# Two transformer blocks on one core: angles, sums of squares and small products moved

### What does this kernel compute?

```python
def rmsnorm(x, g):
    xf = x.astype(jnp.float32)
    y = xf * lax.rsqrt(jnp.mean(xf * xf, axis=-1, keepdims=True) + EPS)
    return (y * g.astype(jnp.float32)).astype(x.dtype)
...
    cos, sin = rotary_tables(positions, x.dtype)
    h = x
    for i in range(DEPTH):
        hn = rmsnorm(h, norm1[i])
        z = hn @ w_in[i]
        u = z[..., :POOL_WIDTH]
        q, k, v = jnp.split(z[..., POOL_WIDTH:], 3, axis=-1)
        q = apply_partial_rotary(q.reshape(B, S, N_ATTN_HEADS, HEAD_DIM), cos, sin)
...
        pool_out = pool_mixer(u, pool_w[i], pool_scale[i])
        attn_out = dilated_mixer(q, k, v)
        h = h + jnp.concatenate([pool_out, attn_out], axis=-1) @ w_out[i]
        hn = rmsnorm(h, norm2[i])
        h = h + jnp.square(jax.nn.relu(hn @ w_up[i])) @ w_down[i]
        gate = jax.nn.sigmoid(rmsnorm(h, norm3[i]) @ w_gate[i])
        h = h + gate * (p[i] @ w_ple[i])
    return rmsnorm(h, final_norm)
```

### What does the change do?

The angles of the rotary tables are computed by VectorE between the halves of the input, not behind both. Ten of the sums of squares (both of the first norm of layer 0, and those of the second and third norm of both layers) are split by VectorE into a high and a low f32r part, and summed by two f32r products with ones, where one float32 product was. The first sum stands three chunks later in TensorE's order; two squares of the second half are taken and added before the first root; the second half's spreads stand three or two chunks later, and the later two channel mixings two chunks later.

```diff
--- before.py
+++ after.py
@@ -204,7 +204,7 @@
     def put_a(u, *job):
         put(2 * PART_A + u // len(CHUNKS_A), u % len(CHUNKS_A), *job)
 
-    put(3, 4, "stat", 0)
+    put(3, 7, "stat", 0)
     put(5, 4, "stat", 1)
     for hf in range(2):
         put(UP_AT[hf], 7, "stat2", hf)
@@ -220,14 +220,14 @@
             put(m0 + k // KC, k % KC, "step", unit, i)
     for c in range(2):
         for hf in range(2):
-            put(26 + c, 0 + 4 * hf, "pool", c, hf)
+            put(26 + c, 4 * hf + 2 * c, "pool", c, hf)
     put(28, 3, "stat_in", 0)
     put(28, 6, "shares", 0)
     for hf in range(2):
         put(30 + 2 * hf, 0, "turn_w", 0, hf)
-        put(30 + 2 * hf, 4, "spread", 0, hf, 0)
-        put(31 + 2 * hf, 0, "spread", 0, hf, 1)
-        put(31 + 2 * hf, 4, "spread", 0, hf, 2)
+        put(30 + 2 * hf, 7 if hf else 4, "spread", 0, hf, 0)
+        put(31 + 2 * hf, 3 if hf else 0, "spread", 0, hf, 1)
+        put(31 + 2 * hf, 6 if hf else 4, "spread", 0, hf, 2)
     put_a(1, "turn_v", 5, 0)
     put_a(4, "turn_v", 5, 1)
     for i in range(STOPS + LAG):
@@ -440,6 +440,8 @@
     rstd = place("rstd", [P, S])
     at_sumsq = cursor[0]
     sumsq = place("sumsq", [P, S])
+    sum_hi = place("sum_hi", [P, S], F32R, at=at_rstd)
+    sum_lo = place("sum_lo", [P, S], F32R, at=at_sumsq)
     at_ple = cursor[0]
     ple_raw = place("ple_raw", [P, 2, P])
     ple_hi = place("ple_hi", [P, 2, P], F32R)
@@ -450,7 +452,8 @@
     p_raw = place("p_raw", [P, 4, 256])
     s_half = place("s_half", [P, HALF])
     ident = place("ident", [P, P])
-    ones = place("ones", [P, P])
+    ones_r = place("ones_r", [P, P], F32R)
+    ones = ones_r[:].bitcast(F32)
     at_mask = cursor[0]
     mask = place("mask", [P, 2, P])
     pool_bd = place("pool_bd", [P, 2, P])
@@ -596,6 +599,7 @@
     const_step = sem("const_step")
     consts_made = sem("consts_made")
     eps_made = sem("eps_made")
+    ones_set = sem("ones_set")
     w_hi_ready = sem("w_hi_ready")
     w_ready = sem("w_ready")
     ple_hi_ready = sem("ple_hi_ready")
@@ -646,6 +650,8 @@
     table_step = sem("table_step")
     half_free = sem("half_free")
     summed = sem("summed")
+    sum_high = sem("sum_high")
+    sum_ready = sem("sum_ready")
     rstd_ready = sem("rstd_ready")
     source_ready = sem("source_ready")
     roped = sem("roped")
@@ -797,6 +803,10 @@
     def stat_no(l, i, hf):
         return STATS * l + 2 * i + hf
 
+    def split_no(l, i, hf):
+
+        return 4 * l + 2 * (i - 1) + hf + 2 if i else hf
+
     def v_no(l, unit, b):
         return 2 * (UNITS * l + unit) + b
 
@@ -989,7 +999,9 @@
         g.affine_select(out=ident[:], in_=ident[:], compare_op=ALU.not_equal, fill=1.0, base=0, pattern=[[-1, P]], channel_multiplier=1).then_inc(consts_made, 1)
         g.memset(small[:, 0:1], 1e-6).then_inc(const_step, 1)
         const_settled()
-        g.memset(ones[:], 1.0).then_inc(eps_made, 1)
+        g.memset(ones[:], 1.0).then_inc(ones_set, 1)
+        pool.wait_ge(ones_set, 1)
+        g.tensor_tensor(ones_r[:], ones[:], ones[:], ALU.mult).then_inc(eps_made, 1)
         pool.wait_ge(eps_made, 1)
         one = ones[:, 0:1].rearrange("p (a b) -> p a b", a=1)
 
@@ -1310,6 +1322,13 @@
             pe.wait_ge(summed, squares_summed)
             t.matmul(side, ones[:], sumsq[:, half_cols(hf)], start=True, stop=True).then_inc(side_done, 1)
 
+        def sum_split(l, i, hf, *job):
+            cols = half_cols(hf)
+            side_starts(l, *job)
+            pe.wait_ge(sum_ready, split_no(l, i, hf) + 1)
+            t.matmul(side, ones_r[:], sum_hi[:, cols], start=True, stop=False)
+            t.matmul(side, ones_r[:], sum_lo[:, cols], start=False, stop=True).then_inc(side_done, 1)
+
         def turn_v(l, unit, b):
             side_starts(l, "turn_v", unit, b)
             pe.wait_ge(half_free, half_no(l, 4 + 3 * unit, 1) + 1)
@@ -1406,12 +1425,14 @@
                 if at != k:
                     continue
                 kind, args = job[0], job[1:]
-                if kind == "stat":
-                    sum_features(l, args[0], sum_no(l - 1, Y_HN1, 7, args[0]) + 1 if l else KC * (args[0] + 1), *job)
+                if kind == "stat" and l:
+                    sum_features(l, args[0], sum_no(l - 1, Y_HN1, 7, args[0]) + 1, *job)
+                elif kind == "stat":
+                    sum_split(l, 0, args[0], *job)
                 elif kind == "stat2":
-                    sum_features(l, args[0], sum_no(l, Y_HN2, 7, args[0]) + 1, *job)
+                    sum_split(l, 1, args[0], *job)
                 elif kind == "stat3":
-                    sum_features(l, args[0], max(sum_no(l, Y_HN3, i, args[0]) for i in range(KC)) + 1, *job)
+                    sum_split(l, 2, args[0], *job)
                 elif kind == "turn_v":
                     turn_v(l, *args)
                 elif kind == "step":
@@ -1842,9 +1863,9 @@
             square(k, 0, k)
         for k in range(2):
             act.dma_start(h_d[0, k], h[:, k]).then_inc(spilled[k], 16)
-        root(0, 0, "stat", 0)
         for k in range(2):
             square(k, 1, KC + k)
+        root(0, 0, "stat", 0)
         act.wait_ge(table_step, 8)
         a.activation(tables[:, 0], ang[:], ACT.Sin).then_inc(sin_done, 1)
         act.wait_ge(table_step, 10)
@@ -2249,6 +2270,14 @@
                 dve.wait_ge(summed, no)
                 v.tensor_tensor(sumsq[:, cols], squares[y % 2], sumsq[:, cols], ALU.add).then_inc(summed, 1)
 
+        def split_sum(l, i, hf, last):
+
+            cols = half_cols(hf)
+            dve.wait_ge(summed, last + 1)
+            v.tensor_copy(sum_hi[:, cols], sumsq[:, cols]).then_inc(sum_high, 1)
+            dve.wait_ge(sum_high, split_no(l, i, hf) + 1)
+            v.tensor_tensor(sum_lo[:, cols], sumsq[:, cols], sum_hi[:, cols].bitcast(F32), ALU.subtract).then_inc(sum_ready, 1)
+
         def lower(hi, lo, gain, k, hf, no):
             cols = half_cols(hf)
             dve.wait_ge(hi_ready, no + 1)
@@ -2266,8 +2295,13 @@
                     if at >= 0:
                         lower(P_hi, P_lo, gains[:, 0, 0], at, hf, KC * hf + at)
             lower(P_hi, P_lo, gains[:, 0, 0], KC - 1, hf, KC * hf + KC - 1)
+            if hf == 0:
+                angles()
         for k in range(KC):
             add_square(k, 0, k, k)
+        split_sum(0, 0, 0, KC - 1)
+        for k in range(2):
+            add_square(k, 1, KC + k, KC + k)
 
         def invert(l, i, hf):
             cols = half_cols(hf)
@@ -2540,6 +2574,8 @@
                 pair_ended(dve, l, f, hf)
                 y, no = y_no(l, Y_HN3, f, hf), sum_no(l, Y_HN3, f, hf)
                 add_square(f, hf, y, no, first=(f == 0))
+                if f == KC - 1:
+                    split_sum(l, 2, hf, no)
                 lower(Q_hi, Q_lo, gains[:, l, 2], f, hf, source_no(l, HN3, f, hf))
 
         def add_to(l, n, hf, dst, old):
@@ -2547,15 +2583,15 @@
             dve.wait_ge(half_done, no + 1)
             v.tensor_tensor(dst, bank[half_bank_no(no)], old, ALU.add).then_inc(half_free, 1)
 
-        angles()
         for l in range(DEPTH):
             for hf in range(2):
                 invert(l, 0, hf)
                 for n in range(2):
                     take_pool_input(l, n, hf)
                 if l == 0 and hf == 0:
-                    for k in range(KC):
+                    for k in range(2, KC):
                         add_square(k, 1, KC + k, KC + k)
+                    split_sum(0, 0, 1, 2 * KC - 1)
             for hf in range(2):
                 scale_rope(l, hf)
             for n in range(2, PART_A):
@@ -2579,6 +2615,8 @@
                 f, hf = divmod(i, 2)
                 add_square(f, hf, y_no(l, Y_HN2, f, hf), sum_no(l, Y_HN2, f, hf))
                 lower(Q_hi, Q_lo, gains[:, l, 1], f, hf, source_no(l, HN2, f, hf))
+                if f == KC - 1:
+                    split_sum(l, 1, hf, sum_no(l, Y_HN2, f, hf))
 
             for f in range(KC):
                 for hf in range(2):
```

### What did one profiled run look like?

The page is one execution under the profiler, slowest core; times in us unless marked ns, Lnnn a source line. Parts: engine busy times, 40 slices in busy tenths (PEclk is TensorE's granted clock), DMA queues, the critical chain, the costliest instruction groups (busy, mean ns, idle before and its releaser), DMA issues.

```text
span 3146.5 us, 39438 instructions
## 1 busy us (share of the span) xinstructions
PE 3116.4 (99%) x14756; PEld 2515.3 (80%) x14756; DVE 2038.8 (65%) x2749; ACT 978.4 (31%) x1847; POOL 1717.0 (55%) x1544
## 2 busy tenths in 40 slices
PE   8999999999999999999999999999999999999999
PEld 6777888888888888777888888888888776788887
DVE  6656576666665765565676666664768988797323
ACT  4222243333332421232343333332432244402112
POOL 5632465666656456532465655655445533476574
PEclk9999999999999999999999999999999999999999
DMA  5111221111112122112131111112111100011112
GB/s 155 50 45 47 75 62 48 54 54 54 49 54 67 51 89 63 40 41 86 48 55 48 53 54 50 53 54 67 46 47 47 34 28 27 21 50 47 51 55 87
DMA packets 306349, 173.73 MB, mean 55 GB/s; under 512 B 61424, under 2 KB 296944, under 8 KB 306160
## 3 DMA queue, kind: packets, MB, share of 16 engines
q1 hardware_dynamic: 287904, 162.55, 17.8%
q10 hardware_dynamic: 18256, 8.67, 0.9%
HBM read 155.13 MB, written 12.91 MB: 53 GB/s over the span
## 4 chain that ended last, share of the span: by engine, by line
PE 94%; DVE 4%; issue 1%; ACT 1%; DMA 0%; ACTq 0%; DVEq 0%; SPq 0%
PE ring L1261 17%; PE ring L1263 17%; PE ring L1262 17%; PE aux L1261 5%; PE aux L1263 5%; PE aux L1262 5%; PE ring L1523 3%; PE ring L1521 3%; PE ring L1522 3%; PE aux L1521 2%; PE aux L1523 2%; PE aux L1522 2%; PE aux L1341 1%; PE aux L1358 1%; PE aux L1628 1%; PE aux L1602 1%
## 5 line engine op out<-in xcount | busy, mean ns | idle before, releaser
L1010 POOL TENSOR_TENSOR w_hi<-w_raw,ones 128x512 fp32r<-128x512 f32 (+3 forms) x408 | 450.1, 1103 | 877.0 <-PE ring L1263 695.1
L1013 POOL TENSOR_TENSOR w_lo<-w_raw,w_hi 128x512 fp32r<-128x512 f32 (+3 forms) x408 | 535.6, 1313 | 32.0
L1261 PE MATMUL ring<-Q_hi,w_hi 128*128 128x512 f32 x1312 | 519.2, 396 | 0.0
L1263 PE MATMUL ring<-Q_hi,w_lo 128*128 128x512 f32 x1312 | 511.2, 390 | 0.0
L1262 PE MATMUL ring<-Q_lo,w_hi 128*128 128x512 f32 x1312 | 511.1, 390 | 0.0
L1261 PEld LDWEIGHTS ring<-Q_hi,w_hi 128*128 128x128 f32 x1312 | 246.2, 188 | 76.6 <-issue 26.3
L1263 PEld LDWEIGHTS ring<-Q_hi,w_lo 128*128 128x128 f32 x1312 | 246.3, 188 | 52.1
L1262 PEld LDWEIGHTS ring<-Q_lo,w_hi 128*128 128x128 f32 x1312 | 246.4, 188 | 50.3 <-issue 1.0
L1261 PE MATMUL ring<-P_hi,w_hi 128*128 128x512 f32 x656 | 270.2, 412 | 3.1 <-DVE pool_u L2291 1.3
L1263 PE MATMUL ring<-P_hi,w_lo 128*128 128x512 f32 x656 | 257.4, 392 | 0.0
L1262 PE MATMUL ring<-P_lo,w_hi 128*128 128x512 f32 x656 | 257.2, 392 | 0.0
(11 more groups left out here) (400 smaller groups left out, 7032.9 us busy)
## 6 DMA issues: line engine op xcount, KB each, us to landing
w_raw<-in_w_in SPq DMA_DIRECT2D x84, 512.0 KB, 3.8
w_raw<-in_w_up SPq DMA_DIRECT2D x64, 512.0 KB, 4.0
w_raw<-in_w_down SPq DMA_DIRECT2D x64, 512.0 KB, 3.4
h_scratch<-h ACTq DMA_DIRECT2D x16, 512.0 KB, 3.6
w_raw<-in_w_gate SPq DMA_DIRECT2D x16, 512.0 KB, 3.9
hx<-h_scratch SPq DMA_DIRECT2D x12, 512.0 KB, 7.6
x_raw<-in_x SPq DMA_DIRECT2D x8, 512.0 KB, 7.7
w_raw<-in_w_out SPq DMA_DIRECT2D x16, 256.0 KB, 2.8
```

What stands on the lines that cost most here:

```text
L1010: g.tensor_tensor(w_hi[:, slot, ks], w_raw[:, slot, ks], one.broadcast_to([P, width, P]), ALU.mult).then_inc(w_hi_ready, 1)
L1013: g.tensor_tensor(w_lo[:, slot, ks], w_raw[:, slot, ks], w_hi[:, slot, ks].bitcast(F32), ALU.subtract).then_inc(w_ready, 1)
L1261: t.matmul(o, wh, xh, start=first, stop=False)
L1263: return t.matmul(o, wl, xh, start=False, stop=last)
```

### What were the times without the change?

| | |
|---|---|
| time, median of 3 runs | 3148.3 us (3148.21 to 3149.29) |
| time of the profiled execution | 3148.26 us |
| its span in the profile | 3146.5 us |
| TensorE (PE) busy | 3116.4 us, 99% |
| VectorE (DVE) busy | 2038.8 us, 65% |
| GpSimd (POOL) busy | 1717.0 us, 55% |
| ScalarE (ACT) busy | 978.4 us, 31% |
| TensorE on the chain that ended last | 94% |
| VectorE on that chain | 4% |

### What did the forecast say?

The prediction took TensorE, busy for 99% of the span, as the bound. Gains of 4.7 (sums), 2.8 (start) and 5.3 us (moved jobs) made 12.8 us; less 2 us, it forecast 3137.5 us, range 3132.5 to 3142.5.

### Faster or slower?

About level: a run takes 0.23% more time than it did.

The changed kernel takes 3156.0 us (median of 18 runs, 3153.32 to 3158.78); the kernel before, in runs beside it, takes 3148.76 us (18 runs, 3147.18 to 3150.38). The ratio is 1.0023, 95% interval 1.0016 to 1.0029: the kernel is 7.2 us slower. The forecast was 3137.5 us. The profiled execution took 3155.79 us, its span is 3153.7 us.

A forecast was written before the change was run, and what follows sets the result against it.

The forecast's parts named there:

- The start: TensorE's wait for the second half's sum: angles in the earlier gap bring that sum about 2.8 us earlier; a wait remains.
- The cheaper sum: Ten sums: two f32r products replace one full-precision product, saving 0.5 us each; nine clear of the start's chain, 4.7 us.
- the deduction of 2 us: Taken off the gains: the split stands ahead of the last lowering before the gate, and the angles may overfill the gap.
- The alternative named for the slower side: Eight later splits each hold TensorE 1.4 us, start gains nothing, moved waits change place: about 3158 us; slower given 0.04.
- The split's length: VectorE's split of a sum adds two operations, put at 1.4 us.
- The moved jobs' 5.3 us: Second half's spreads (3.7 us wait for rows) and channel mixing (1.6 us for pool_lo), moved later, should lose these waits.

### Why was the prediction wrong?

The prediction summed three gains, 4.7 us from nine cheaper sums (nine times its 0.51 us is 4.6), 2.8 us from the start and 5.3 us from two waits that the moved jobs would shed, took off 2 us and came to 3137.5 us. The kernel takes 3156.0 us, 7.2 us more than before.

**The main cause** is that the moved mixings and the split ahead of the second norms made new waits for TensorE on results that VectorE and ScalarE give late. With the two mixings put back alone the kernel took 3151.0 us, with the second norms' sums put back alone 3150.5 us, and with both and the spreads put back 3144.2 us, 3.5 us under the kernel before (3147.65 us in the same runs). The changed kernel stands 7.2 us above it. About 3 of the 7.2 us, in the profiled execution, are products at TensorE's lower clock behind two of the new waits: there the granted clock was 0.66 over 5 us, where it was 1.00 before, and products stood 0.43 us apart instead of 0.23 us. The prediction had no term for that.

**The start was right in its mechanism, and in its size partly by luck.** It was forecast to bring the second half's sum 2.8 us earlier, with a wait that remains. That sum began 2.2 us earlier (the first reciprocal came at 42.77 us, not at 42.3 us), and a wait of 3.3 us remained; TensorE ran 2.84 us ahead a little later because 0.6 us more were gained behind that sum. The lead was still 2.8 us at the mixings when the later parts were undone, and ended as part of the 3.5 us.

**The cheaper sum was right in its price and wrong in its payer.** An f32r pair was to save 0.5 us each; where nothing waits, at the third norms, two sums saved 0.9 us in each layer, 0.45 us each. But the split that feeds the pair is work for VectorE in front of TensorE, and the deduction of 2 us looked for it in the wrong place, ahead of the gate. There it cost nothing that shows. At the second norms the first half's sum used to be ready 2.5 us before TensorE took it, and now a lowering of 1.7 us (the low part of an activation) and behind it the split of 2.9 us stand between the last add and the product: waits of 1.97 and 1.98 us, the second of them followed by eight products at half pace. Net of the cheaper products the two second norms cost 1.4 and 2.9 us. With the same split ahead of the lowering most of the wait might go, by these figures; no run shows it. The alternative named for the slower side, every later split holding TensorE by 1.4 us with no gain at the start, had the mechanism of the split but not the place or the size: two of the eight did it, for longer. That its 3158 us lies near the 3156.0 us measured is chance.

**The split's length was mis-sized**, at 1.4 us. In that stretch GpSimd splits weights almost without a pause, and the same two operations of VectorE took 1.26 and 1.63 us, against 0.41 and 0.69 us a few microseconds later when GpSimd was idle. With the last sum left in PSUM, so that no operation of the split has both operands in SBUF or copies within it, they took 0.68 and 0.69 us beside the same GpSimd work, TensorE's waits there fell from 4.0 to 0.9 us, and the kernel took 3149.3 us, 1.0 us above the kernel before. The Trainium skill, "SBUF — State Buffer", section "Who interferes with whom", states that a VectorE instruction with two SBUF inputs contends with a GpSimd instruction that reads SBUF, that a cast can do so too, and that one with at most one SBUF input outside the two-port modes does not; this case's traces agree in all three (1.63 and 1.26 us against 0.69 and 0.68 us). The angles show the other side of it: their ten small operations took 5.9 us where they stood before, 3.9 us of that in two operations that ended just after (0.05 us) a weight split and the last of three memsets of 0.96 us on GpSimd; in the gap, where GpSimd had only memsets of 0.1 us, all ten took 2.4 us.

**The moved jobs' 5.3 us was the step that failed outright.** The prediction took two waits of TensorE from a list, 3.7 us for the spreads of the softmax shares and 1.6 us for the channel mixings of the pooling, and counted both as saved because jobs were moved by more than that. For the mixings these were the waits of another job: of the four mixings in a layer the second waited (0.92 and 0.63 us), while the change moves the third and the fourth, which waited for nothing. So the 1.6 us could not be saved, and the second still waits, 1.28 and 0.58 us. For both kinds of job the prediction also reckoned as if only TensorE's order moved. But each job's result is taken by ScalarE and VectorE in their own order, and that order moved with it:

- The third mixing passed from ahead of an attention step to behind it. ScalarE now makes the step's exponentials and issues two transfers before it takes the mixing, at 213.8 us of a product begun at 210.6 us; the fourth mixing needs the bank and waits 1.0 us in each layer. TensorE lost 2.1 and 2.0 us over the mixings of the two layers. With the third mixing alone ahead of the step again the kernel took 3153.0 us, 4.7 us above the kernel before, and TensorE lost 0.8 us in either layer, so its place is worth about 2.5 us. What remains of the mixings' cost is not taken apart further.
- The later spreads did shed their 3.7 us of waits (for the tile rows, which they spread). But two of the second half's three results came to lie behind the attention step on VectorE, and the values (v_feat) behind them: TensorE waits 2.85 us for these in each layer before it turns them. With the spreads put back alone, the waits for the values fell from 6.5 to 1.4 us, those for rows came back with 3.8 us, and the kernel took 3153.9 us: nothing was gained, and the 1 us between this and the change is within the uncertainty.

### What carries over to other kernels?

A wait in the list says which result was late, summed over all instructions of a line: find first which of them waits, since here the jobs that were moved were in part not those that waited. Nor does it say that the consumer has time: before a small job is moved later, follow its result through the in-order queues of the engines that take it, and see what passes ahead of it there and what stands behind it. Work moved from the bounding engine to a neighbour is free only where the result was early by more than the work takes there, with all that stands ahead of it; look up each place by itself, since of ten equal sums here two got a new wait of 2 us and four were pure gain. A new wait can cost more than its length, by products at the lower clock behind it. Price such an operation in the stretch where it will stand, with what GpSimd does there, and give it at most one operand in SBUF when the other may come from PSUM.

### What did the runs show of the hardware that was not expected?

The same cast and subtraction of 128x512 took 0.41 and 0.69 us with GpSimd idle and 1.26 and 1.63 us beside its weight splits; from PSUM they took 0.68 and 0.69 us beside the same splits, so that reading PSUM is slower for the cast alone (0.68 us with GpSimd idle too) and faster in company.

Two waits of TensorE of the same length, 1.97 and 1.98 us at the same point of layers 0 and 1, were answered differently by the clock: the granted clock of the 5 us behind the wait was 1.00 in layer 0 and 0.66 in layer 1, where products then stood 0.43 us apart for eight products. It does not go by the layer: with the spreads put back, and with the third mixing alone put back, the same wait in layer 0 (1.98 and 1.97 us) was followed by 0.66 over 420 to 425 us. And the wait for the values in layer 0 was followed by 0.66 in the changed kernel (2.85 us long) and by 1.00 (2.86 us, 265 to 275 us) with the third mixing put back. What decided between them is not shown.
